# Moving the cached keys forward, the cached values into block 2's value phase, and the sample's chain into block 3's input phase

## The chip, the cores and the metric

The kernel runs on one core of one Trainium2 chip, with one launch. The metric is the device time of that core in microseconds (us). The engines are PE (matrix multiply), DVE (vector), ACT (scalar functions), POOL (which here issues all gathers) and SP (which issues most other transfers). All numbers are float32.

## What is computed

One step of a decoder layer, for a prompt of 512 tokens and for 8 sample tokens, each of which has 4096 cached positions. The layer is attention (two kinds of heads, MLA and FoX), an output projection, and a feed-forward part, PEER, which fetches single experts:

```python
def token_mixers(xn, past, ...):
    proj = jnp.einsum('btd,de->bte', xn, w_in)
    ...                                   # norms, rope, forget gates, cached rows put in front
    o_mla = causal_block_attention((q_nope, q_pe), (k_nope, kpe_all), v_mla, pos, k_pos, ...)
    o_fox = causal_block_attention((fq,), (fk_all,), fv_all, pos, k_pos, ..., c_q=c[:, n_past:], c_k=c)
    mixed = jnp.concatenate([rmsnorm(o_mla...), rmsnorm(o_fox...)], axis=-1)
    return jnp.einsum('bte,ed->btd', mixed, w_o), (ckv, kpe, fk, fv, logf)

def peer_ffn(xn, w_peer_q, peer_sub_keys, peer_u, peer_v):
    q = (x @ w_peer_q) ; s = scores against 128 sub-keys, for 8 heads and two halves
    top 16 of each half, top 16 of their 256 sums -> expert (8 heads x 16 = 128 per token), gate = softmax
    act = gelu(einsum('thkd,td->thk', peer_u[expert], x))
    y   = einsum('thk,thkd->td', gate * act, peer_v[expert])

h = x + token_mixers(rmsnorm(x)) ;  y = h + peer_ffn(rmsnorm(h))
```

Each token thus fetches 128 rows of `peer_u` and 128 rows of `peer_v`, of 1024 numbers each. Each sample token also reads 32 pages of cached keys and 32 of cached values, 128 positions to a page.

## The kernel before

**Stages.** The prompt's 512 tokens are four blocks of 128. The projections and the prompt's own attention come first, until some 560 us. Then each block b has an input phase and a value phase.

In the *input phase* (`u_dots`, `u_phase`) POOL gathers 128 tiles. Tile k holds, for each of the block's 128 tokens on its own partition, the `peer_u` row of its k-th expert. DVE takes the dot product of each tile with the tokens' inputs (line 1325). At the end ACT applies the gelu, DVE multiplies by the gates (1334), PE turns the 128x128 result (`turn_w`, 1854), and DVE writes it to the weights W (1338).

In the *value phase* (`v_phase`) POOL gathers 128 tiles of `peer_v`, tile k with token k's 128 experts on the partitions. PE multiplies each by that token's column of W, in two halves of 512 columns (`half`, line 1863). The second half of token k is issued beside the first of token k+1, unless work from `between` stands between them: then it is issued alone, ahead of that work. `between` maps a token to work that PE does ahead of it, and that work comes ahead of the wait for the token's tile.

**The ring.** All gathered tiles go through `ring`, eight slots, tile q in slot q % 8. POOL issues gathers strictly in order (line 532), each behind a wait until the slot's former tile is used: `u_used` counts DVE's dots, `v_used` the prompt tiles that PE has multiplied, `s_u` DVE's dots of the sample.

**Cached pages.** They are worked in units of four pages, 64 units of keys (pages, `kt_pool` and `kpe_pool`) and 64 of values (`vn_pool`). SP loads them (`load_unit`) into `kbuf`, four slots, a slot free again when PE has counted `k_used`. A key unit is four `score_step`s on PE with ACT's squares between them, and eight units are a chunk that DVE combines (`combine_chunk`). Before the change, key units 0 to 11 stand in block 1's input phase, 12 to 25 in block 1's value phase (`step_beside`: one unit to eight tokens, from token 16), 26 to 63 in block 2's input phase. All eight chunks together make the softmax (`soften_1`, ACT's exp over 4096 columns, `soften_2`). Then value units 0 to 23 stand in block 2's value phase, one to four tokens from token 26, and 24 to 63 in block 3's input phase, where PE runs them one behind the other (`value_units`, matmuls at 1995 and 1999).

**The sample's chain.** Once all value units are in, the eight sample tokens go through heads, output projection (`project_s`), second norm, PEER queries (`queries_s`), sub-key scores and their top experts. Before the change this is on DVE behind block 3's input phase and on PE between tokens of block 3's value phase. Behind that phase come the sample's 16 tiles: POOL gathers eight of `peer_u`, then eight of `peer_v`. For each, `spread_s` on PE (line 2122) repeats a sample token's input over all partitions, DVE takes the dot (1513), and after the gelu PE multiplies the eight `peer_v` tiles (2138). DVE adds (1523) and ACT stores the sample's rows.

**What sets the order.** Every engine runs its own list in the order written by hand; the dictionaries handed to `u_phase` and `v_phase` place work by dot or token number. SP's queue is one list of transfers, with waits between them.

## Time and profile before

| | |
|---|---|
| runs, us | 2481.0, 2420.45, 2468.51; median 2468.51 |
| profiled execution, us | 2406.41, its span 2404.6 |
| instructions | 32036 |
| mean granted clock of PE | 0.860 |
| busy share of the span | PE 73%, DVE 47%, ACT 15%, POOL 52% |
| bytes moved | 784.77 MB, mean 326 GB/s |

The three runs lie 60 us apart, and the profiled execution is below all of them. In the trace, "DMA share" is the mean busy share of the core's 16 DMA engines (it can read slightly over 1), PEclk the clock that was granted to PE, where 1.0 is 2.4 GHz and 0.5 is 1.2 GHz. A PE instruction that is busy may be waiting in the pipeline, so its share is not its use. "Idle before" is the engine's idle time ahead of an instruction and what ended it.

### The profile page before, as it was taken

What the parts mean: (1) busy time and instruction counts of PE and PEld (TensorE: products, weight loads), DVE (VectorE), ACT (ScalarE), POOL (GpSimd) and SP (SyncE); (2) the same over time, 40 slices, a digit from 0 to 9 for tenths busy, and PEclk for the clock granted to TensorE, in tenths of its full rate; (3) what the DMA queues carried; (4) which work ended last, traced back from release to release, by engine and by line L of the source; (5) the groups of instructions that cost most, each with busy time, mean ns of one, the idle gap of its engine ahead of it and who ended that gap; (6) DMA issues with size and microseconds to landing.
All of it is one profiled execution on the core that took longest, in us unless ns stands there. A gap on an engine that the chain in (4) does not pass through costs nothing.

```text
span 2404.6 us, 32036 instructions
## 1 busy us (share of the span) xinstructions
PE 1760.3 (73%) x11231; PEld 701.7 (29%) x11231; DVE 1132.3 (47%) x2727; ACT 355.7 (15%) x761; POOL 1240.2 (52%) x1076
## 2 busy tenths in 40 slices
PE   8998848857777819789998899967774232347768
PEld 2555736522112413233333333411111000011112
DVE  1543788877403776470026655337002555521442
ACT  1223213301000202212122233320000000000000
POOL 0000236656767878465668765346443744724672
PEclk9999869968999959899998999989997555567997
DMA  5104548898999999999999999969999999989995
GB/s 214 30 21 175 187 148 273 288 411 320 346 367 357 346 369 384 367 330 392 399 373 375 399 397 379 347 249 393 403 404 408 405 404 404 404 335 356 346 349 204
DMA packets 258555, 784.77 MB, mean 326 GB/s; under 512 B 36593, under 2 KB 45450, under 8 KB 254938
## 3 DMA queue, kind: packets, MB, share of 16 engines
q0 software_dynamic: 150784, 547.43, 60.4%
q1 hardware_dynamic: 106442, 231.08, 25.9%
q10 hardware_dynamic: 1168, 4.23, 0.5%
q8 instruction: 88, 1.44, 0.2%
q14 instruction: 73, 0.60, 0.1%
HBM read 775.80 MB, written 6.81 MB: 325 GB/s over the span
## 4 chain that ended last, share of the span: by engine, by line
PE 43%; DMA 22%; SPq 12%; issue 9%; DVE 7%; POOL 5%; ACT 1%; another core or an unknown queue 1%; DVEq 0%; ACTq 0%; POOLq 0%
DMA arena<-peer_v,idxT 16%; PE ps L1863 10%; PE ps L1925 9%; SPq L491 8%; PE ps L1549 7%; POOL arena L532 5%; PE ps L1911 3%; SPq L489 3%; DVE arena L1325 2%; DMA arena<-peer_u,eidx 2%; DMA arena<-kpe_pool 2%; PE ps L1941 2%; PE ps L1664 2%; DMA arena<-vn_pool 1%; PE ps L1789 1%
## 5 line engine op out<-in xcount | busy, mean ns | idle before, releaser
L532 POOL DMA_INDIRECT arena<-peer_u,eidx x512 | 669.8, 1308 | 666.7 <-DVE eidx L1238 278.4
L1325 DVE CUSTOM_DVE_ANT_0 arena<-arena 128x1024 f32<-128x1024 f32 x512 | 617.9, 1223 | 694.4 <-DMA arena<-peer_u,eidx 532.2
L532 POOL DMA_INDIRECT arena<-peer_v,idxT x512 | 515.8, 1007 | 448.2 <-PE ps L1863 339.6
L1863 PE MATMUL ps<-arena 128*32 128x512 f32 x2048 | 559.2, 652 | 181.2 <-DMA arena<-peer_v,idxT 144.5
L1925 PE MATMUL ps<-arena 128*128 128x512 f32 x512 | 299.5, 669 | 16.5 <-DMA arena<-kpe_pool 13.6
L1995 PE MATMUL ps<-arena 128*32 128x512 f32 x512 | 108.0, 850 | 219.0 <-DMA arena<-vn_pool 219.0
L1863 PEld LDWEIGHTS ps<-arena 128*32 128x32 f32 x2048 | 95.2, 113 | 560.3 <-DMA arena<-peer_v,idxT 421.7
L838 ACT ACTIVATE arena<-ps 128x512 f32<-128x512 f32 x256 | 150.8, 596 | 435.7 <-PE ps L1925 314.2
L1549 PE MATMUL ps<-arena 128*128 128x512 f32 (+3 forms) x400 | 172.4, 585 | 0.4 <-DVE arena L986 0.4
L1911 PE MATMUL ps<-arena 128*32 128x128 f32 x2048 | 143.5, 285 | 21.8 <-issue 15.5
L1911 PEld LDWEIGHTS ps<-arena 128*32 128x32 f32 x2048 | 69.3, 111 | 117.7 <-issue 104.5
L1925 PEld LDWEIGHTS ps<-arena 128*128 128x128 f32 x512 | 79.6, 195 | 72.8 <-issue 54.8
L1941 PE MATMUL ps<-arena 128*32 128x128 f32 x2048 | 89.4, 286 | 11.8 <-issue 11.6
L1789 PE MATMUL ps<-arena 128*128 128x512 f32 x192 | 90.0, 627 | 7.8 <-issue 5.1
L1549 PEld LDWEIGHTS ps<-arena 128*128 128x128 f32 (+1 forms) x400 | 66.7, 171 | 93.1 <-issue 92.6
L860 ACT ACTIVATE arena<-ps 128x128 f32<-128x128 f32 x32 | 8.9, 278 | 535.6 <-PE ps L1973 380.4
L1995 PEld LDWEIGHTS ps<-arena 128*32 128x32 f32 x512 | 16.0, 125 | 240.5 <-issue 131.1
L1941 PEld LDWEIGHTS ps<-arena 128*32 128x32 f32 x2048 | 64.2, 113 | 65.8 <-issue 51.9
L1664 PE MATMUL ps<-arena 128*128 128x512 f32 x128 | 63.2, 637 | 11.8 <-DVE arena L1114 11.8
L1627 PE MATMUL ps<-con,arena 128*128 128x128 f32 x160 | 29.5, 310 | 44.1 <-ACT arena L675 44.1
L1611 PE MATMUL ps<-arena 96*128 96x128 f32 (+7 forms) x128 | 52.7, 497 | 5.4 <-ACT arena L666 4.5
L1789 PEld LDWEIGHTS ps<-arena 128*128 128x128 f32 x192 | 38.0, 202 | 53.9 <-issue 50.5
(310 smaller groups left out, 1564.1 us busy)
## 6 DMA issues: line engine op xcount, KB each, us to landing
arena<-kt_pool SPq DMA_DIRECT2D x256, 320.0 KB
arena<-vn_pool SPq DMA_DIRECT2D x256, 320.0 KB
arena<-w_q SPq DMA_DIRECT2D x16, 1024.0 KB, 13.6
arena<-w_in SPq DMA_DIRECT2D x8, 1236.0 KB, 16.0
arena<-w_o SPq DMA_DIRECT2D x16, 512.0 KB, 5.1
arena<-w_q SPq DMA_DIRECT2D x4, 2048.0 KB, 11.3
arena<-peer_u,eidx POOLq DMA_INDIRECT x512
arena<-peer_v,idxT POOLq DMA_INDIRECT x512
```

The costliest lines, as they stand in the source:

```text
L491: sp.dma_start(kbuf[:, slot, j, :], src[bass.ds(pg, 1), :, :] .rearrange("a p n -> p (a n)")).then_inc(k_in[slot], 16)
L532: pool.indirect_dma_start(ring[:, q % RING, :], None, table, bass.IndirectOffsetOnAxis(ap=index, axis=0)).then_inc(g[q % RING], 16)
L838: nc.scalar.activation(sqd[:, m % 2, :], ps[:, 2 + m % 2, :], ACT.Square).then_inc(sqd_done, 1)
L1325: V_.tensor_tensor_reduce(rows, rows, x, 1.0, 0.0, ALU.mult, ALU.add, acc[:, k:k + 1]).then_inc(u_used, 1)
L1549: ins = T_.matmul(ps[0:n, i, 0:w], xn[t % 2][:, c, 0:n], win[:, c, 512 * i:512 * i + w], start=(c == 0), stop=(c == DC - 1))
L1664: last = T_.matmul(ps[:, OPB[b] + i, :], mixT[b][:, c, :], wo_ch[c][:, 512 * i:512 * i + 512], start=(c == 0), stop=(c == DC - 1))
L1789: last = T_.matmul(ps[:, RB[b][i], :], xT2[:, c * P:(c + 1) * P], wq[:, c, 512 * i:512 * i + 512], start=(c == 0), stop=(c == DC - 1))
L1863: return T_.matmul(ps[32 * j:32 * j + 32, i, :], W32[:, j, c, :], ring[:, q % RING, 512 * i:512 * i + 512], start=(c == 0), stop=(c == 31) ...
L1911: last = T_.matmul(ps[32 * j:32 * j + 32, 4 + s % 2, 2 * P:3 * P], dcon[:, E_HM + 32 * (4 * par + q):E_HM + 32 * (4 * par + q) + 32], sqd[ ...
L1925: T_.matmul(ps[:, 2 + m % 2, :], wkd[:, q * P:(q + 1) * P], kbuf[:, slot, :, 512:640], start=True, stop=True).then_inc(n_ps, 1)
L1941: T_.matmul(ps[32 * j:32 * j + 32, 4 + s % 2, 0:P], qz[:, c, 2 * j + par, :], kbuf[:, slot, j, c * P:(c + 1) * P], start=(par == 0 and c = ...
L1995: T_.matmul(ps[32 * j:32 * j + 32, 4 + par, :], pTd[:, s % 2, 32 * j:32 * j + 32], kbuf[:, slot, j, 0:512], start=False, stop=True, tile_p ...
```

## The change

- Key units 12 to 31 stand in block 1's value phase, one to six tokens from token 8 on, and only 32 to 63 in block 2's input phase.
- In block 2's input phase, `combine_chunk` stands at other dots, the last at dot 108, with `soften_1` at 112 and `soften_2` at 118. ACT runs its exp ahead of block 2's gelu.
- All 64 value units stand in block 2's value phase, one to every two tokens from token 1 on. SP loads units to the 40th of them ahead of the sample's first weights.
- The sample's chain up to its scores stands in block 3's input phase: on DVE at dots 18 to 65, on PE as a list ahead of `turn_w(3)`. The transfer of the sub-keys waits for `s_op` where it waited for all of block 3's dots. `skT_s` and the small weight tile `w8` have other addresses.
- DVE still takes the sample's top experts behind block 3's dots, beside the value phase. PE turns them at token 70.
- The sample's 16 tiles are gathered between block 3's `peer_v` tiles: eight `peer_u` ahead of token 88's, eight `peer_v` ahead of token 112's. `v_row` gives the numbers in the ring. The prompt tiles 88 to 95 then wait for the sample's dots (`s_u`), and the tiles 112 to 119 for PE's products of the sample's `peer_v` tiles (`s_v_used`, `s_v`).
- PE spreads sample tokens 0 and 1 ahead of token 85, and token k ahead of token 86 + k; it multiplies the sample's tile k ahead of token 112 + k.
- The sample's result is stored ahead of block 3's.

```diff
 CW = PAST // NCH
-K_U1, K_V1, K_U2 = range(0, 12), range(12, 26), range(26, 64)
-V_V2, V_U3 = range(0, 12), range(12, NPG)
+K_U1, K_V1, K_U2 = range(0, 12), range(12, 32), range(32, 64)
+S_U, S_V = 88, 112
 HPG = [4, 2, 1, 1]
...
+
+        def v_row(b, k):
+            return 2 * P * b + P + k + (BD * ((k >= S_U) + (k >= S_V)) if b == NB - 1 else 0)
+
+        S_U_ROW = v_row(NB - 1, S_U - 1) + 1
+        S_V_ROW = v_row(NB - 1, S_V - 1) + 1
...
-            for n in range(NU + 2, NU + 2 * V_U3[2]):
+            for n in range(NU + 2, NU + 40):
                 load_unit(n)
 
             sp.wait_ge(soft_exp, 1)
@@ -510,15 +521,15 @@
                 sp.dma_start(wo_s[c], w_o[:, c, :]).then_inc(swo_in, 16)
             for c in (0, 1, 2, 7):
                 sp.dma_start(wq_s[c], w_q[:, c, :]).then_inc(swq_in, 16)
-            for n in range(NU + 2 * V_U3[2], 2 * NU):
+            for n in range(NU + 40, 2 * NU):
                 load_unit(n)
             sp.wait_ge(k_used, 4 * NPG)
-            sp.dma_start(hs[0:BD, :], x_sample).then_inc(sx_in, 16)
             for c in range(3, DC):
                 sp.dma_start(wo_s[c], w_o[:, c, :]).then_inc(swo_in, 16)
+            sp.dma_start(hs[0:BD, :], x_sample).then_inc(sx_in, 16)
             for c in (3, 4, 5, 6):
                 sp.dma_start(wq_s[c], w_q[:, c, :]).then_inc(swq_in, 16)
-            sp.wait_ge(u_used, P * NB)
+            sp.wait_ge(s_op, 1)
             sp.dma_start(skT_s, sub_keys).then_inc(ssk_in, 16)
...
                 for k in range(P):
                     if b == 1 and k % 8 == 4:
                         gather_logf(k // 8)
-                    if k >= RING:
+                    if b == NB - 1 and k == S_U:
+                        pool.wait_ge(idxT_done, NB + 1)
+                        for j in range(BD):
+                            pool.wait_ge(v_used, P * b + S_U - RING + j + 1)
+                            gather(peer_u, idxS[:, j:j + 1], S_U_ROW + j)
+                    if b == NB - 1 and k == S_V:
+                        for j in range(BD):
+                            pool.wait_ge(v_used, P * b + S_V - RING + j + 1)
+                            gather(peer_v, idxS[:, j:j + 1], S_V_ROW + j)
+                    if b == NB - 1 and S_U <= k < S_U + BD:
+                        pool.wait_ge(s_u, k - S_U + 1)
+                    elif b == NB - 1 and S_V <= k < S_V + BD - 1:
+                        pool.wait_ge(s_v_used, k - S_V + 1)
+                    elif b == NB - 1 and k == S_V + BD - 1:
+                        pool.wait_ge(s_v, 1)
+                    elif k >= RING:
                         pool.wait_ge(v_used, P * b + k - RING + 1)
                     else:
                         pool.wait_ge(u_used, P * (b + 1) + k - RING + 1)
-                    gather(peer_v, idxT[:, gcol(k):gcol(k) + 1], 2 * P * b + P + k)
-            pool.wait_ge(idxT_done, NB + 1)
-            for k in range(BD):
-                pool.wait_ge(v_used, P * NB + k - RING + 1)
-                gather(peer_u, idxS[:, k:k + 1], 2 * P * NB + k)
-            for k in range(BD):
-                pool.wait_ge(s_u, k + 1)
-                gather(peer_v, idxS[:, k:k + 1], 2 * P * NB + BD + k)
-
+                    gather(peer_v, idxT[:, gcol(k):gcol(k) + 1], v_row(b, k))
...
             score_units(K_U2[4:])
-            gelu(2)
-            load_h(2)
             act.wait_ge(soft_max, 1)
             nc.scalar.activation(SA, SA, ACT.Exp, bias=dsm[:, 44:45], accum_out=dsm[:, 36:37])
             nc.scalar.activation(dsm[:, 35:36], dsm[:, 32:33], ACT.Exp, bias=dsm[:, 34:35]).then_inc(soft_exp, 1)
-            copy_probabilities(V_V2)
+            gelu(2)
+            load_h(2)
+            copy_probabilities(range(NPG))
             gate_exp(3)
-            copy_probabilities(V_U3[:4])
             store_y(2)
-            copy_probabilities(V_U3[4:])
-            gelu(3)
-            load_h(3)
...
+            gelu(3)
+            load_h(3)
             gate_exp(4)
+            act.wait_ge(s_u, BD)
+            nc.scalar.activation(acc[:, 0:BD], acc[:, 0:BD], ACT.Gelu).then_inc(s_gelu, 1)
...
+                        120: [lambda: combine_chunk(0)]})
             top_subkeys_of(2)
             top_experts(2)
             open_gates(2)
-            combine_chunk(0)
             combine_chunk(1)
-            u_phase(2, {4: [lambda: decays(0)], 8: [lambda: add_y(1)], 16: [lambda: copy_idxT(2)],
-                        24: [lambda: combine_chunk(2)], 32: [lambda: finish_gates(2)], 40: [lambda: combine_chunk(3)],
-                        56: [lambda: decays(1), total_decay], 64: [lambda: combine_chunk(4)],
-                        90: [lambda: combine_chunk(5)], 114: [lambda: combine_chunk(6)]})
-            combine_chunk(7)
-            soften_1()
-            soften_2()
+            combine_chunk(2)
+            u_phase(2, {4: [lambda: decays(0)], 6: [lambda: combine_chunk(3)], 8: [lambda: add_y(1)],
+                        16: [lambda: copy_idxT(2)], 24: [lambda: finish_gates(2)], 34: [lambda: combine_chunk(4)],
+                        56: [lambda: decays(1), total_decay], 60: [lambda: combine_chunk(5)],
+                        86: [lambda: combine_chunk(6)], 108: [lambda: combine_chunk(7)], 112: [soften_1],
+                        118: [soften_2]})
+            copy_self()
             top_subkeys_of(3)
             top_experts(3)
             open_gates(3)
-            u_phase(3, {8: [lambda: add_y(2)], 16: [lambda: copy_idxT(3)], 32: [lambda: finish_gates(3)]})
...
+            u_phase(3, {8: [lambda: add_y(2)], 16: [lambda: copy_idxT(3)], 18: [sample_heads], 24: [sample_mixture],
+                        28: [sample_mixture_mean], 31: [sample_mixture_scale], 34: [lambda: finish_gates(3)],
+                        36: [sample_mixture_gain], 58: [sample_add_x], 62: [sample_mean], 65: [sample_norm2]})
...
-            add_y(3)
             for k in range(BD):
-                q = 2 * P * NB + k
+                q = S_U_ROW + k
...
+            dve.wait_ge(s_gelu, 1)
+            V_.tensor_tensor(w8[:, 0:64:9], acc[:, 0:BD], dsm[:, 56:64], ALU.mult).then_inc(s_w, 1)
...
+            last.then_inc(s_y, 1)
+            add_y(3)
...
-                i, o = (k - first) // 8, (k - first) % 8
-                if 0 <= i < len(units) and o % 2 == 0:
-                    score_step(units[i], o // 2, i > 0)
+                i, o = (k - first) // 6, (k - first) % 6
+                if 0 <= i < len(units) and o in (0, 2, 3, 5):
+                    score_step(units[i], (0, 2, 3, 5).index(o), i > 0)
...
-            v_phase(1, {}, lambda k: step_beside(K_V1, 16, k))
+            v_phase(1, {}, lambda k: step_beside(K_V1, 8, k))
             turn_idx(2)
             score_units(K_U2)
+            turn_self()
             turn_w(2)
-            values_at = {26 + 4 * i: lambda v=2 * V_V2[0] + i: value_unit(v) for i in range(2 * len(V_V2))}
-            v_phase(2, {20: open_values, **values_at})
+            values_at = {2 + 2 * (v - 1): lambda v=v: value_unit(v) for v in range(1, NU)}
+            v_phase(2, {1: lambda: (open_values(), value_unit(0)), **values_at})
             turn_idx(3)
-            value_units(V_U3)
-            turn_w(3)
...
-            v_phase(3, {4: turn_latents, 8: heads_by_token, 16: lambda: turn_s(mxs[0:BD, :], 1), 22: lambda: project_s(0), 26: lambda: project_s(1),
-                        32: lambda: turn_s(xs2, 2), 40: lambda: queries_s(0, 4), 42: lambda: queries_s(4, 8),
-                        48: turn_queries_s, 54: scores_s, 116: turn_experts_s})
-            for k in range(BD):
-                spread_s(k)
...
+            def values_s(k):
+                if k == 0:
+                    pe.wait_ge(s_w, 1)
+                    pe.wait_ge(s_u, BD)
+                q = S_V_ROW + k
                 pe.wait_ge(g[q % RING], 16 * (q // RING + 1))
                 for i in range(2):
-                    last = T_.matmul(ps[0:BD, i, :], w8[:, 8 * k:8 * k + 8],
-                                     ring[:, q % RING, 512 * i:512 * i + 512], start=(k == 0), stop=(k == BD - 1))
-            last.then_inc(s_v, 1)
+                    last = T_.matmul(ps[0:BD, 4 + i, :], w8_of[k], ring[:, q % RING, 512 * i:512 * i + 512],
+                                     start=(k == 0), stop=(k == BD - 1), skip_group_check=True)
+                last.then_inc(s_v_used if k < BD - 1 else s_v, 1)
+
+            turn_latents()
+            heads_by_token()
+            turn_s(mxs[0:BD, :], 1)
+            project_s(0)
+            project_s(1)
+            turn_s(xs2, 2)
+            queries_s(0, DC)
+            turn_queries_s()
+            scores_s()
+            pe.wait_ge(s_qT, 1)
+            turn_w(3)
+            beside = {70: turn_experts_s, 85: lambda: (spread_s(0), spread_s(1))}
+            for k in range(2, BD):
+                beside[S_U - 2 + k] = lambda k=k: spread_s(k)
+            for k in range(BD):
+                beside[S_V + k] = lambda k=k: values_s(k)
+            v_phase(3, beside)
```

## Rows read from the trace of the kernel before

**Rows 1.** The page: rate by slice, the gathers' queue (packets, MB, share), HBM
```profile
GB/s 214 30 21 175 187 148 273 288 411 320 346 367 357 346 369 384 367 330 392 399 373 375 399 397 379 347 249 393 403 404 408 405 404 404 404 335 356 346 349 204
...
q0 software_dynamic: 150784, 547.43, 60.4%
...
HBM read 775.80 MB, written 6.81 MB: 325 GB/s over the span
```

**Rows 2.** Windows, all engines: length, busy us (instructions), PEclk, DMA share, GB/s
```profile
core 0: us, PE busy (x) PEld busy (x) DVE busy (x) ACT busy (x) POOL busy (x), PEclk, DMA share, GB/s
...
758.00:840.00 82.00, 71.60 (x233) 37.41 (x233) 67.58 (x113) 15.53 (x28) 65.55 (x55) 0.94 0.95 348
...
1081.00:1240.00 159.00, 156.01 (x1350) 59.80 (x1350) 4.33 (x7) 31.05 (x54) 96.61 (x103) 1.00 1.03 396
...
1583.00:1836.00 253.00, 178.28 (x899) 39.14 (x892) 59.59 (x221) 7.79 (x17) 127.88 (x126) 0.93 1.01 390
1836.00:2119.00 283.00, 82.06 (x558) 23.80 (x559) 159.87 (x262) 4.72 (x17) 158.74 (x130) 0.52 1.03 405
...
2362.00:2404.00 42.00, 36.20 (x56) 10.66 (x56) 10.82 (x20) 1.07 (x2) 7.51 (x8) 0.68 0.43 137
```

**Rows 3.** Windows, line 1863 alone (PE and weight loads), the four value phases
```profile
571.00:757.00 186.00, 137.21 (x512) 19.84 (x512) 0.95 0.95 350
1010.00:1241.00 231.00, 129.53 (x512) 26.33 (x512) 0.96 0.99 372
1579.00:1837.00 258.00, 161.68 (x512) 26.89 (x512) 0.92 0.99 385
2152.00:2357.00 205.00, 130.76 (x512) 22.14 (x512) 0.93 0.95 352
```

**Rows 4.** Windows, line 1955 alone (a key unit's last matmuls), block 2's input phase
```profile
1326.00:1395.00 69.00, 3.18 (x68) 1.09 (x60) 0.95 1.03 397
1395.00:1461.00 66.00, 3.58 (x64) 1.24 (x64) 0.97 1.02 384
1461.00:1523.00 62.00, 3.46 (x64) 1.31 (x64) 1.00 1.01 383
```

**Rows 5.** Timeline, block 2: start, length, instruction, idle before and its releaser
```profile
1512.81 0.43 DVE L1356 TENSOR_SCALAR arena<-arena 128x512 f32<-128x512 f32 x1 [15.66 <-ACT arena L852]
...
1517.24 1.22 DVE L1325 CUSTOM_DVE_ANT_0 arena<-arena 128x1024 f32<-128x1024 f32 x1
...
1577.93 0.29 DVE L1334 TENSOR_TENSOR acc<-acc,gate 128x128 f32<-128x128 f32 x1 [38.65 <-ACT acc L813]
...
1579.23 5.51 PE L1863 MATMUL ps<-arena 128*32 128x512 f32 x30 [0.48 <-DVE arena L1338]
...
1583.13 1.20 POOL L532 DMA_INDIRECT arena<-peer_v,idxT  x1 [40.55 <-PE ps L1863]
...
1583.56 4.43 DVE L1375 CUSTOM_DVE_ANT_0 arena<-arena 128x4096 f32<-128x4096 f32 x1
...
1587.76 1.05 PE L1863 MATMUL ps<-arena 128*32 128x512 f32 x4 [3.02 <-DMA arena<-peer_v,idxT]
...
1588.80 3.71 ACT L885 ACTIVATE arena<-arena 128x4096 f32<-128x4096 f32 x1 [9.67 <-DVE arena L1379]
```

**Rows 6.** Timeline, the same columns: value unit, slow row, and the sample's tail
```profile
1837.23 1.06 PE L1995 MATMUL ps<-arena 128*32 128x512 f32 x8
...
2166.93 1.92 PE L1863 MATMUL ps<-arena 128*32 128x512 f32 x4 [1.98 <-DMA arena<-peer_v,idxT]
...
2354.71 1.90 PE L1863 MATMUL ps<-arena 128*32 128x512 f32 x6 [0.94 <-DMA arena<-peer_v,idxT]
...
2362.71 20.84 PE L2122 MATMUL ps<-arena 8*128 8x512 f32 x24 [2.47 <-issue]
...
2385.62 15.36 PE L2138 MATMUL ps<-arena 128*8 128x512 f32 x32 [2.07 <-DVE arena L1520]
...
2402.33 0.54 ACTq L920 DMA_DIRECT2D y_sample<-arena  x1
```

102 lines of the change are left out of this document (56 added, 46 removed).

## The prediction

> **What bounds the kernel now.** I read the page first for the DMA queues [rows 1]. Of 784 MB, 547 go through POOL's gathers: 1,040 expert rows of 0.524 MB and a few log gates. From slice 9 on, the rate stands between 330 and 410 GB/s, so from about 560 us the kernel is mostly a transfer schedule. The change leaves out no byte, so it can win only where the engines are not full, and loses where they become so.
>
> Then the windows by stage, to see how full each one is [rows 2]. Cached units beside gathers run at 396 to 405 GB/s. Gathers alone, with DVE dotting, make 348. The last 42 us make 137. The matmul windows of the value phases [rows 3] give lengths: 186 us for block 0 (rows only), 231 for block 1 (14 key units), 258 for block 2 (24 value units), 205 for block 3 (rows and the sample's chain). Between block 2's value phase and block 3's lie 315 us: block 3's dots, and 40 value units beside them.
>
> **Part 1, six more key units in block 1.** A key unit is 4 x 336 KB = 1.376 MB. Eight tokens and one unit are 5.57 MB, at 396 GB/s 14.1 us. Now six tokens and one unit are 4.52 MB, 11.4 us. 20 units take 228, with 12 for the eight tokens ahead (1.45 each, 186/128), 240 where 231 stand [rows 3]. As DVE's sorting slows POOL in the first 70 us, I take **+12**; the six units' bytes at 396 GB/s bound it above by 21, and nothing gained bounds it below.
>
> **Part 2, block 2's input phase.** It spans 1240 to 1579. Before, the dots end at 1539.3: the 38.65 us of idle time ahead of the multiply at 1577.93 show it, while ACT held the gelu behind PE's key units [rows 5]. Key units run at eight in 62 to 69 us [rows 4] (eight matmuls of this line to a unit), so the 32nd of this phase was done near 1523, 283 after the start. Now combinations stand at dots 34, 60, 86 and 108 and each holds DVE until its eight units are there, as the one at 1512.81 already did for 15.66 us. At the 32nd unit some 12 fewer rows have passed: 6 MB, up to 16 us; I take 10, so 273. Behind it: a combination (4.4, from 1512.81 to the next dot at 1517.24), the softmax's reduction (4.43 plus small steps, about 5.2), 20 dots at 1.22 (24), the rest of the softmax and ACT's last keys (3), gelu and turning (5). Part of this overlaps ACT's 3.71 us exp. Together 41. The value phase opens 314 after the start, where it was 339: **-25**. Bounds: -40 (units bound by transfer, 255 us) and 0 (each gate adding a stall). Value phase 2 starts at 1579 + 12 - 25 = 1566.
>
> **Part 3, all 64 value units in value phase 2.** A value unit is 1.31 MB. With eight rows and four units loaded ahead, there remain 120 rows (62.9 MB), 60 units (78.6) and SP's first sample weights (three chunks of 0.52 and four of 1.05 MB, 5.8): 147 MB. At the 404 GB/s of mixed stretches, 365 us; with a start of 5, the phase ends at 1936, PE being hidden. For two tokens and a unit the engines want 2.36 MB, 5.84 us; PE wants about 4.2 (1.05 overlapped row, two uncovered halves, 1.5 for the unit [rows 5, 6], its transpose) at 2.4 GHz. At 1.2 GHz it would want 8.4 and become the bound; that is a rival.
>
> **Part 4, block 3's input phase.** The 40 units that filled this stretch at 405 GB/s are gone; 348 with dots remains: 55 gathers in 82 us, 1.49 each [rows 2]. Seven rows come early, 121 remain: 181 us at 1.5. SP's further weights (five chunks and four, 6.8 MB), which wait for no slot, add 17, less 4 of slack, and first latency 6. The sample's steps on DVE (some 12 us of work) mostly fit in the 0.28 us that each dot (1.22) leaves free. DVE waits for the projection at dot 58: 32 matmuls at 0.85 are 27 us, the 22 dots before it give 33, so it just hides; without that cover it costs up to 20. Sum 200, from 180 to 225. Dots end at 2136 and value phase 3 starts at 2141, for 2152 before: **-11** in all so far.
>
> **Part 5, value phase 3.** Nearest is block 0's phase: rows alone, DVE sorting at its head, 185 us. The start at the low clock after a thin PE stage adds about 5 (a row is 1.92 there [rows 6], above the transfer's 1.45). Sixteen sample rows at 1.3 add 21. Now the ring. A prompt row 88+j takes the slot of sample u row j, so its gather waits for dot j, which waits for its spread. Spreads 3 to 7 run at tokens 89 to 93, ahead of which PE waits for rows 88 to 92. So three rows are in flight, not eight. I walked through the eight rows with 4.7 us from gather to matmul and 3.4 us of PE a token (two halves and a spread: eight matmuls at 0.43): row 96 lands 13 late. **+13**, from 5 to 27.
>
> The value side is harsher. Row 112+j takes the slot of sample v row j, freed by the product of that row, which PE runs at token 112+j, behind the wait for row 111+j. One row is in flight at a time. From a gather with nothing before it in the queue to PE's matmul is 1587.76 - 1583.13 = 4.63 us [rows 5]; a semaphore on the way adds about 0.3. Then PE does the row's two halves, uncovered, and the next sample product: eight matmuls, 3.4 us at 2.4 GHz, 6.8 at 1.2 (0.43 and 0.85 each; 24 in 20.84 at the low clock, 32 in 15.36 mostly at the high one [rows 6]). A round trip is 8.4 or 11.8. The first hides behind sample rows landing; seven remain: 59 or, with the first at the high clock, 79, where transfer would want 9. Which level? In 1836 to 2119 PE was busy 29% and stayed at 0.52 of the clock [rows 2]. Here it is 40% at the high level. I take the low one, and 4 more for the eight rows behind: **+74**, from +45 to +85.
>
> The Trainium skill, "TensorE: Matmul & The Clock Gate", section "HAM oscillation — how this bites in real kernels", says that bursts of matmuls parted by waits for DMA put the clock back each time, so that each burst starts cold; by it too the low level holds. The Trainium skill, "DMA: Bandwidth & Descriptors", section "Anatomy of one DMA — SWDGE (gpsimd) path", gives a transfer as 2.0 us plus bytes over 436 GB/s, an estimate of 3.2 us for a row; the trace has 4.63 with the issue in it. By the page the seven trips would be 10 us shorter and the end at 2436; by the row it is 2446.
>
> The phase takes 185 + 5 + 21 + 13 + 74 = 298 and ends at 2439; it was 204.
>
> **Part 6, the tail.** From the last prompt matmul (2354.71 + 1.90) to the end were 48 us: spreads, sample dots, gelu, products, an addition [rows 6]. Now there is only block 3's addition (1.3 and its wait) and its 512 KB store, some 7: **-41**.
>
> **Sum.** 2439 + 7 = 2446 against the span of 2404.6: +41, or +1.7%: -11 to the start of value phase 3, +94 in it, -41 behind it. The profiled execution (2406.4) is faster than all three runs, of median 2468.5; the added waits are of fixed length, so I add the same 41: **2510**.
>
> **Rivals.**
> *Tail hidden, rows at pace.* If the gathers of rows 89 to 95 and 113 to 119 overlapped, value phase 3 would be 211 and the end 2359, -46. For it: the last 42 us really ran at 137 GB/s [rows 2]. Against it: the order of waits, read from the code. It decides once the two stalls cost under 41 together; a round trip would have to be under 5 us. That would be 2425 by the median. Chance 0.08.
> *Round trips at the high clock.* Stalls of 13 + 50: end 2422, +17, 2486. For it: the clock stayed high at 70% busy in value phases. Chance 0.2.
> *The chain holds DVE.* In block 3's dots the projection, the weights and the transposes at the low clock come late; ring and POOL stop: +25 on the forecast, 2535. For it: 0.52 of the clock in that stretch [rows 2]; against it: the 0.28 a dot, 36 us in all. Chance 0.15.
> *PE bounds value phase 2.* If a third of the 64 pairs ran at the low clock, 21 x 2.6 = 55 more: 2565. Against it: 0.93 granted in 1583 to 1836 with PE 70% busy. Chance 0.1.
> *The move does nothing.* Units could starve in value phase 2 as SP issues late, and end beside block 3's dots as before; the queue orders them all first, so they can't. Chance 0.02, the time unchanged.
>
> **From this to the numbers.** The forecast itself holds 0.45, own range 2490 to 2530. The range goes from 2445 (half of the first rival, and the noise of the runs, which is 60 us wide) to 2560. 2% is 49 us, about what a measurement of this kernel can tell from no change. Faster than that: most of the noise on the first rival, 0.05. Slower: the last two rivals and a third of the forecast, 0.39. Within: 0.56.
>
> **What would show it.** In the changed trace: value phase 2 of about 370 us at 400 GB/s; dots of block 3 in about 200 at 350; value phase 3 near 300; seven gathers 10 to 12 us apart near its end at a clock of 0.5, with DMA under 150 GB/s; 7 us behind the last matmul. Gathers there under 6 us apart, or input phase 3 over 230 us, would prove me wrong.

## The result and the profile after

The changed kernel takes 2504.89 us (median of four runs, 2499.67 to 2556.82), where the kernel before took 2444.48 (median of four, 2399.1 to 2481.0). The ratio is 1.036, with a 95% interval of 1.024 to 1.049: slower. Ratios, here and below, count only executions within 1.5% of their kernel's fastest (here also two more of the changed kernel, 2472.64 and 2505.3 us), so they are not the quotient of the medians, which is 1.025. The forecast was 2510, 1.7% slower, and it gave 0.56 to a change within 2% and only 0.39 to a larger loss.

The first profiled execution of the changed kernel took 2556.82 us, with a pause in block 1 (last section), so the stages are read from the next profile of the same kernel (first experiment). Its windows, all engines, with the columns of [rows 2]:

```profile
core 0: us, PE busy (x) PEld busy (x) DVE busy (x) ACT busy (x) POOL busy (x), PEclk, DMA share, GB/s
1006.00:1258.00 252.00, 247.94 (x2270) 95.94 (x2271) 64.11 (x225) 52.92 (x93) 137.81 (x144) 0.98 1.00 376
...
1258.00:1594.00 336.00, 259.45 (x2830) 108.29 (x2823) 190.78 (x312) 95.70 (x162) 192.55 (x142) 0.87 0.92 340
1594.00:1988.00 394.00, 251.44 (x1572) 77.36 (x1572) 58.00 (x216) 9.06 (x33) 127.74 (x128) 0.82 1.01 390
1988.00:2204.00 216.00, 35.74 (x173) 12.07 (x169) 161.56 (x279) 8.99 (x20) 160.95 (x128) 0.59 0.93 343
2204.00:2360.00 156.00, 118.54 (x385) 20.19 (x385) 60.38 (x224) 2.01 (x3) 93.85 (x95) 0.88 0.89 330
2360.00:2404.00 44.00, 36.22 (x103) 6.46 (x101) 4.01 (x10) 0.21 (x1) 24.35 (x26) 0.89 0.77 282
2404.00:2486.00 82.00, 40.28 (x91) 6.49 (x92) 1.28 (x2) 0.00 (x0) 16.86 (x18) 0.69 0.38 131
```

The first row is value phase 1, the second block 2's input phase, the third value phase 2, the fourth block 3's input phase; the last three are value phase 3. The stages beside those of before ([rows 3] and the stretches between them):

| stage, us | before | forecast | after |
|---|---|---|---|
| start of value phase 1 | 1011 | 1011 | 1006 |
| value phase 1 | 230 | 242 | 253 |
| block 2's input phase | 338 | 314 | 335 |
| value phase 2 | 258 | 370 | 394 |
| block 3's input phase | 315 | 205 | 216 |
| value phase 3 | 204 | 298 | 282 |
| behind it | 48 | 7 | 5 |
| span | 2404.6 | 2446 | 2491.5 |

So the end comes 87 us later, where 41 were forecast. Value phase 3 and the tail together, where the forecast saw the loss, went as it said (+35, forecast +53). The rest of the loss, 52 us, stands ahead of them, where the forecast had a gain of 11.

The place of the first forecast loss is seen in POOL's timeline of this profile, around the sample's tiles (start, length, instruction, idle before and its releaser):

```profile
2353.08 0.93 POOL L543 DMA_INDIRECT arena<-peer_v,idxT  x1 [11.99 <-DVE acc L1553]
2360.34 0.94 POOL L543 DMA_INDIRECT arena<-peer_v,idxT  x1 [6.33 <-DVE acc L1553]
2366.03 0.94 POOL L543 DMA_INDIRECT arena<-peer_v,idxT  x1 [4.74 <-DVE acc L1553]
...
2406.91 0.93 POOL L543 DMA_INDIRECT arena<-peer_v,idxT  x1 [0.30 <-issue]
2419.00 0.94 POOL L543 DMA_INDIRECT arena<-peer_v,idxT  x1 [11.15 <-PE ps L2175]
2426.05 0.94 POOL L543 DMA_INDIRECT arena<-peer_v,idxT  x1 [6.12 <-PE ps L2175]
2434.19 0.94 POOL L543 DMA_INDIRECT arena<-peer_v,idxT  x1 [7.20 <-PE ps L2175]
2441.93 0.94 POOL L543 DMA_INDIRECT arena<-peer_v,idxT  x1 [6.80 <-PE ps L2175]
2452.59 0.94 POOL L543 DMA_INDIRECT arena<-peer_v,idxT  x1 [9.72 <-PE ps L2175]
2460.82 0.94 POOL L543 DMA_INDIRECT arena<-peer_v,idxT  x1 [7.30 <-PE ps L2175]
2468.86 0.94 POOL L543 DMA_INDIRECT arena<-peer_v,idxT  x1 [7.10 <-PE ps L2175]
2470.10 0.94 POOL L543 DMA_INDIRECT arena<-peer_v,idxT  x1 [0.30 <-issue]
```

Line 543 is the gather, 1553 the sample's dot, 2175 the product of a sample tile. After 2406.91 each prompt row waits for a product that frees its slot: seven gathers take 62 us, and then, with no such wait, they follow every 1.24. PE's timeline shows what lies between two of them (line 1902 is a prompt row's matmul, 2175 a sample tile's product):

```profile
2430.23 1.06 PE L1902 MATMUL ps<-arena 128*32 128x512 f32 x1 [4.51 <-DMA arena<-peer_v,idxT]
2430.24 1.88 PE L2175 MATMUL ps<-arena 128*8 128x512 f32 x2
...
2438.27 1.06 PE L1902 MATMUL ps<-arena 128*32 128x512 f32 x1 [4.42 <-DMA arena<-peer_v,idxT]
...
2446.05 3.62 PE L1902 MATMUL ps<-arena 128*32 128x512 f32 x4 [4.46 <-DMA arena<-peer_v,idxT]
2449.47 2.85 PE L2175 MATMUL ps<-arena 128*8 128x512 f32 x4
```

A round trip: from the gather's start at 2426.05 to the matmul at 2430.23, 4.2 us; PE's eight matmuls (1902 and 2175 in turn), 3.6 us; 0.3 to the next gather at 2434.19. That is 8.1. Five of the seven trips are like it, 7.0 to 8.2 us. In the other two, at 2412.99 and at 2446.05, the four matmuls of line 1902 run first and those of 2175 behind them. PE then takes 6.3 us in the second, and its trip is 10.7; the first trip is 12.1, as its gather also lies behind eight of the sample's.

### The profile page after: what moved, and what is told of

It reads as the page before. It is cut to its first block, busy times and chain, and to the rows that moved or that the text cites. A ratio compares the mean times of both kernels' runs of the same rounds, so it can differ in the third digit from the quotient of the medians.

```text
span 2555.0 us, 32038 instructions
## 1 busy us (share of the span) xinstructions
PE 1788.7 (70%) x11231; PEld 720.8 (28%) x11231; DVE 1129.0 (44%) x2727; ACT 355.4 (14%) x761; POOL 1197.8 (47%) x1076
## 4 chain that ended last, share of the span: by engine, by line
PE 48%; DMA 21%; issue 11%; DVE 8%; SPq 5%; POOL 3%; another core or an unknown queue 2%; ACT 2%; DVEq 0%; ACTq 0%; POOLq 0%
PE ps L1964 11%; PE ps L1902 9%; DMA arena<-peer_v,idxT 9%; DMA arena<-vn_pool 8%; PE ps L1588 6%; PE ps L1950 4%; DVE arena L1341 4%; PE ps L1828 4%; POOL arena L543 3%; DMA arena<-peer_u,eidx 3%; PE ps L1980 3%; SPq L502 2%; PE ps L1703 2%; SPq L500 2%
## 5 line engine op out<-in xcount | busy, mean ns | idle before, releaser
L543 POOL DMA_INDIRECT arena<-peer_u,eidx x512 | 638.7, 1247 | 677.3 <-DVE eidx L1254 278.8
L543 POOL DMA_INDIRECT arena<-peer_v,idxT x512 | 506.7, 990 | 650.9 <-PE ps L1902 404.1
L1902 PE MATMUL ps<-arena 128*32 128x512 f32 x2048 | 587.4, 665 | 144.8 <-DMA arena<-peer_v,idxT 122.2
L1964 PE MATMUL ps<-arena 128*128 128x512 f32 x512 | 310.8, 692 | 6.1 <-issue 4.4
L1902 PEld LDWEIGHTS ps<-arena 128*32 128x32 f32 x2048 | 109.7, 118 | 495.9 <-DMA arena<-peer_v,idxT 351.5
L1950 PE MATMUL ps<-arena 128*32 128x128 f32 x2048 | 156.4, 292 | 56.2 <-issue 42.6
L2036 PE MATMUL ps<-arena 128*32 128x512 f32 x512 | 89.9, 741 | 141.1 <-DMA arena<-vn_pool 139.4
L1950 PEld LDWEIGHTS ps<-arena 128*32 128x32 f32 x2048 | 70.8, 112 | 161.4 <-issue 140.9
L1964 PEld LDWEIGHTS ps<-arena 128*128 128x128 f32 x512 | 82.2, 201 | 66.8 <-issue 64.6
L1980 PE MATMUL ps<-arena 128*32 128x128 f32 x2048 | 95.5, 285 | 7.3 <-issue 7.2
L1828 PE MATMUL ps<-arena 128*128 128x512 f32 x192 | 91.6, 636 | 8.7 <-ACT arena L777 8.7
L1980 PEld LDWEIGHTS ps<-arena 128*32 128x32 f32 x2048 | 68.2, 113 | 60.3 <-issue 47.1
L1703 PE MATMUL ps<-arena 128*128 128x512 f32 x128 | 63.2, 637 | 11.8 <-DVE arena L1130 11.8
L2036 PEld LDWEIGHTS ps<-arena 128*32 128x32 f32 x512 | 13.0, 117 | 177.7 <-DMA arena<-vn_pool 90.7
```

Source lines behind the costliest of these rows:

```text
L543: pool.indirect_dma_start(ring[:, q % RING, :], None, table, bass.IndirectOffsetOnAxis(ap=index, axis=0)).then_inc(g[q % RING], 16)
L1703: last = T_.matmul(ps[:, OPB[b] + i, :], mixT[b][:, c, :], wo_ch[c][:, 512 * i:512 * i + 512], start=(c == 0), stop=(c == DC - 1))
L1828: last = T_.matmul(ps[:, RB[b][i], :], xT2[:, c * P:(c + 1) * P], wq[:, c, 512 * i:512 * i + 512], start=(c == 0), stop=(c == DC - 1))
L1902: return T_.matmul(ps[32 * j:32 * j + 32, i, :], W32[:, j, c, :], ring[:, q % RING, 512 * i:512 * i + 512], start=(c == 0), stop=(c == 31) ...
L1950: last = T_.matmul(ps[32 * j:32 * j + 32, 4 + s % 2, 2 * P:3 * P], dcon[:, E_HM + 32 * (4 * par + q):E_HM + 32 * (4 * par + q) + 32], sqd[ ...
L1964: T_.matmul(ps[:, 2 + m % 2, :], wkd[:, q * P:(q + 1) * P], kbuf[:, slot, :, 512:640], start=True, stop=True).then_inc(n_ps, 1)
```

## The experiments

Every ratio is to the kernel before, run beside it on the same chip, with a 95% interval. The medians of the kernel before lay between 2404 and 2444 from chip to chip, so kernels are compared by their ratios. All kernels here do the whole computation. "After" in a diff means the changed kernel.

### The changed kernel again

No edit.

> The changed kernel once more, for a second profile. The first one had a pause of POOL in block 1's input phase and is 50 us longer than the other runs. My theory (two serial stretches in block 3's value phase make the change slower): value phase 3 again near 290 us, with rows 92 to 95 about 7 us apart and rows 113 to 119 about 8 us apart, whatever the total, which should be near 2500. Rival (the loss sits in the earlier stages, above all in block 1's and 2's input phases, which were 37 us later than forecast in the first profile): value phase 3 is then no longer than 270 in this profile, or value phase 3 starts after 2200.

Measured: 1.032 (1.028 to 1.037), median 2477.48 against 2403.96. Its stages are those of the table above. Value phase 3 is the 282 us that the theory wants (near 290), with the seven gathers 8.9 apart in the mean, while rows 92 to 95 stand 3.7 to 7.3 apart, less than the 7 expected. One condition of the rival holds too: the phase starts at 2204, behind 2200. Both parts of the loss are there. The two results agree within their intervals; this one is used below, being the narrower.

### The eight products together

```diff
-            for k in range(BD):
-                beside[S_V + k] = lambda k=k: values_s(k)
+            beside[S_V] = lambda: [values_s(k) for k in range(BD)]
```

PE multiplies all eight sample `peer_v` tiles ahead of token 112. The order of gathers and their waits are untouched; each of the slots is only freed in the order in which the ring asks for it.

> One edit: PE multiplies all eight of the sample's peer_v tiles ahead of token 112, not one ahead of each token from 112 to 119. The tiles are then used in the order in which they lie in the ring, and up to eight gathers are in flight. Same work, same bytes. My theory: seven round trips of 8 us (56) become seven transfers of 1.3 (9), so 45 us less than the changed kernel, near 2458. Rival (the stretch is bound by PE at the low clock, not by the order): the eight products and sixteen halves still take 8 x 6.8 = 54 us at the low clock, and under 10 us is won.

Measured: 1.015 (1.010 to 1.020). POOL's timeline of this kernel, the rows that wait for the products:

```profile
2405.89 0.94 POOL L543 DMA_INDIRECT arena<-peer_v,idxT  x1 [0.49 <-PE ps L2175]
2407.33 0.94 POOL L543 DMA_INDIRECT arena<-peer_v,idxT  x1 [0.50 <-PE ps L2175]
2408.75 0.94 POOL L543 DMA_INDIRECT arena<-peer_v,idxT  x1 [0.48 <-PE ps L2175]
2410.17 0.94 POOL L543 DMA_INDIRECT arena<-peer_v,idxT  x1 [0.49 <-PE ps L2175]
```

They still wait for line 2175, but 0.5 us and not 7: the gathers come every 1.43. Value phase 3 takes 225 us where it took 282. The ratio fell by 1.7%, some 42 us (expected 45). So the interleaving of products with tokens is what made the gathers go one at a time, and it is half of the whole loss.

### The spreads together

```diff
-            for k in range(2, BD):
-                beside[S_U - 2 + k] = lambda k=k: spread_s(k)
+            beside[S_U] = lambda: [spread_s(k) for k in range(2, BD)]
```

> One edit: PE spreads sample tokens 2 to 7 ahead of token 88, not one ahead of each token from 88 to 93. My theory: the gathers of rows 91 to 95 no longer wait for the rows before them; in the changed kernel's profile they were issued 13.1, 7.3, 7.3, 7.3 and 5.7 us apart, 41 us where five transfers take 7; the six spreads one behind the other, with a dot between, take 6 x 3.1 = 19 us, so 15 to 25 less than the changed kernel, near 2480. Rival (PE at the low clock is the bound, spreads of 3.5 us each whoever waits): six spreads and sixteen halves still stand in line, and under 8 us is won.

Measured: 1.029 (1.023 to 1.034), from 1.032; the intervals overlap. Alone, this edit is not told from none by the time; 0.4% is some 9 us, where 15 to 25 were expected. The stage tells more. Value phase 3 of this kernel, all engines:

```profile
2231.00:2499.00 268.00, 188.47 (x578) 34.94 (x578) 65.98 (x235) 1.84 (x4) 134.72 (x138) 0.83 0.76 278
```

It is some 15 us shorter than the 282 of the changed kernel.

### Both together

Both diffs above.

> Both edits, products together ahead of token 112 and spreads together ahead of token 88. My theory: the two stretches are separate in time, so their gains add: 60 to 70 us less than the changed kernel, near 2438, and value phase 3 near 225 us. That is within 1% of the kernel before, as the rest of the change should leave it 10 to 20 us ahead. Rival (the loss is in earlier stages): the gains come, but the kernel stays over 30 us behind the kernel before.

Measured: 1.002 (0.996 to 1.009), 3.0% or some 72 us less than the changed kernel, where 60 to 70 were expected. Against the kernel with only the products together it is 1.3% less, 30 us, where alone the spreads counted for 0.4%; both have intervals of half a per cent to either side. By the stage they count for less: value phase 3 takes 216 us, 9 less than with only the products together. So they are worth 9 us here and 15 alone, in one profile each, and the forecast of 13 lies between. The windows of the two kernels for all of value phase 3, columns as above, this one first and the changed kernel second:

```profile
2202.00:2418.00 216.00, 175.42 (x578) 32.45 (x574) 65.48 (x230) 1.80 (x3) 136.14 (x138) 0.90 0.93 345
```
```profile
2204.00:2486.00 282.00, 195.03 (x578) 33.14 (x578) 65.67 (x234) 2.21 (x4) 135.06 (x139) 0.83 0.72 265
```

The same 578 matmuls and the same bytes; with the sample's work in ring order the rate is 345 GB/s, near the 350 of block 0's rows alone [rows 3]. The two serial stretches are worth 3.0 of the 3.2%. What is left is no proof that the rest of the change is free: this kernel's value phase 3 and the 5 us behind it are 31 us shorter than the 252 before, and its value phase 3 starts 49 later than before.

### The gates of block 2 later

The kernel with both together, and the combinations of key chunks (line 1372) later among block 2's dots:

```diff
-   34: [lambda: combine_chunk(4)], ... 60: [lambda: combine_chunk(5)],
-   86: [lambda: combine_chunk(6)], 108: [lambda: combine_chunk(7)], 112: [soften_1], 118: [soften_2]
+   48: [lambda: combine_chunk(4)], ... 80: [lambda: combine_chunk(5)],
+   106: [lambda: combine_chunk(6)], 121: [lambda: combine_chunk(7)], 122: [soften_1], 127: [soften_2]
```

> On top of both orders mended (products together, spreads together), one more edit: in block 2's input phase the combinations of key chunks 4 to 7 stand at dots 48, 80, 106 and 121 (were 34, 60, 86, 108), the softmax's two parts at 122 and 127 (were 112, 118). In the changed kernel's second profile DVE stood 29.4, 11.5, 16.9 and 27.1 us idle before these four. Theory A (the gates stand too early; that is why block 2's input phase gained nothing over the kernel before): the four waits sum to under 40 us, the phase is 15 to 25 us shorter, ratio to the kernel before 0.992 to 0.996. Rival (the phase is bound by PE's key units at 7 to 8 us each, whatever DVE does): the waits fall, but the softmax's tail is longer behind the last unit, and the time stays within 8 us of the kernel without this edit (ratio 1.002).

DVE's timeline of the changed kernel has these waits in block 2's input phase:

```profile
1358.73 0.43 DVE L1372 TENSOR_SCALAR arena<-arena 128x512 f32<-128x512 f32 x1 [29.42 <-ACT arena L870]
...
1421.43 0.43 DVE L1372 TENSOR_SCALAR arena<-arena 128x512 f32<-128x512 f32 x1 [11.49 <-ACT arena L870]
...
1487.69 0.43 DVE L1372 TENSOR_SCALAR arena<-arena 128x512 f32<-128x512 f32 x1 [16.91 <-ACT arena L870]
...
1555.28 0.43 DVE L1372 TENSOR_SCALAR arena<-arena 128x512 f32<-128x512 f32 x1 [27.11 <-ACT arena L870]
```

That is 84.9 us. The kernel with later gates has no wait at the first two of them, and these at the others:

```profile
1498.66 0.43 DVE L1372 TENSOR_SCALAR arena<-arena 128x512 f32<-128x512 f32 x1 [24.75 <-ACT arena L870]
...
1562.97 0.43 DVE L1372 TENSOR_SCALAR arena<-arena 128x512 f32<-128x512 f32 x1 [36.81 <-ACT arena L870]
```

That is 61.6 us. The time did not follow: 1.005 (1.002 to 1.008) from 1.002 (0.996 to 1.009). Value phase 2 starts 327 us after value phase 1's end, where it was 338 and 335; those 8 to 12 us are within what block 2's input phase differs from profile to profile (with the early gates 316 to 341, with the later ones 327 and 334). My theory, that the early gates cost time, fell in its ratio (0.992 to 0.996), though the waits fell only to 61.6 and not under the 40 that it wanted; the rival, no gain beyond 8 us, holds. It fits that the gates only choose where DVE waits and the last key unit ends the phase, but this isn't shown by itself.

### The keys as before

The kernel with both together, and the keys' part undone: 14 key units in value phase 1 and 38 in block 2's input phase, gates and ACT's order as in the kernel before, and the value units at tokens 14 to 125 of block 2 rather than 1 to 127.

```diff
-K_U1, K_V1, K_U2 = range(0, 12), range(12, 32), range(32, 64)
+K_U1, K_V1, K_U2 = range(0, 12), range(12, 26), range(26, 64)
...
```

> Both orders mended, and the keys undone: 14 key units in block 1's value phase and 38 in block 2's input phase, combinations and softmax where the kernel before has them, ACT's gelu ahead of the exp; the first value unit then stands at token 12 of block 2's value phase and all 64 up to token 125. Theory A (moving six key units forward costs block 1's value phase 23 us and gives block 2's input phase nothing): from block 1's value phase to block 2's 569 us as in the kernel before, where the kernel with moved keys has 592, so 15 to 25 us less than that kernel, ratio 0.992 to 0.996. Rival (the bytes must go through somewhere; value units bunched behind token 12 cost in block 2's value phase what is won ahead): the ratio stays within 0.004 of 1.002.

Measured: 1.002 (0.999 to 1.005), just as with the keys forward, and as the rival had it; theory A wanted 0.992 to 0.996. Value phase 1 is back to 226 us, the input phase behind it takes 346 and value phase 2 takes 400, 6 more than with the keys forward. (The profiled execution took 2451.96, with a median of 2416.38, and has the pause of the last section in block 1, ahead of these stages.) So moving the keys forward neither wins nor loses anything that these runs can tell.

### A quarter of the values back in block 3

The kernel with later gates; value units 48 to 63 beside block 3's dots, and the sample's steps on DVE at dots 52 to 99.

```diff
-            values_at = {2 + 2 * (v - 1): lambda v=v: value_unit(v) for v in range(1, NU)}
+            values_at = {2 + (8 * (v - 1)) // 3: lambda v=v: value_unit(v) for v in range(1, 48)}
...
```

> On top of the later gates: 48 value units in block 2's value phase (three to eight tokens) and the last 16 in block 3's input phase, with the sample's steps on DVE at dots 52 to 99 (were 18 to 65). Theory (block 3's input phase moves only 343 GB/s with gathers alone, so its free 60 GB/s over 215 us can carry 13 of the 21 MB): block 2's value phase is some 50 us shorter, block 3's input phase 20 to 30 longer, together 20 to 30 us less than the kernel with later gates. Rival (a late sample chain pushes PE's queries behind the dots, and the value phase waits for it): block 3's value phase starts more than 15 us behind the last dot, and the time is the same or longer.

Measured: 0.999 (0.995 to 1.003), from 1.005. The windows from the start of value phase 2 to the start of value phase 3, first of this kernel, then of the one with later gates:

```profile
1604.00:2198.00 594.00, 284.59 (x1743) 87.70 (x1743) 220.71 (x499) 18.68 (x54) 273.95 (x256) 0.70 0.99 383
```
```profile
1583.00:2193.00 610.00, 294.39 (x1744) 91.76 (x1746) 220.76 (x500) 18.54 (x54) 286.46 (x256) 0.73 0.98 374
```

The same work in 16 us less, and the rate in block 3's input phase rises from 343 to 369 GB/s, with SP's transfers beside POOL's gathers. In the eight profiles with all 64 units in value phase 2 this stretch takes 604 to 611 us, so the gain is 11 to 18, under the 20 to 30 expected. Value phase 2 is 55 shorter, block 3's input phase 39 longer. By the ratio the gain is 0.6%, some 14 us, but the two intervals just overlap. So about 1 us for a unit is read from the profiles, on these 16 units; the sample's steps on DVE moved with them.

### The sample's tiles behind block 3

The changed kernel, but with all 16 sample tiles behind the prompt's rows, as before the change.

```diff
-S_U, S_V = 88, 112
+S_U, S_V = 128, 128
...
```

> Only the sample's rows undone: its 16 tiles come behind block 3's 128, as in the kernel before; everything else is the changed kernel. Theory A (the rows between tokens cost more than the tail that they hide; the forecast put 13 + 74 + 21 of them against 41): the tail is 49 us again, value phase 3 some 195, so 244 where the changed kernel had 287: ratio 1.010 to 1.018, 35 to 45 us less than the changed kernel and 15 to 35 more than the one with both orders mended. Rival (the sample's rows were never the trouble, the two orders merely shift waits): the time is that of the changed kernel, 1.032.

Measured: 1.009 (1.004 to 1.013), just under the 1.010 to 1.018 expected, and 2.3% under the changed kernel. Its windows, value phase 3 and what is behind it:

```profile
2179.00:2364.00 185.00, 137.73 (x514) 19.86 (x514) 54.10 (x214) 0.42 (x2) 125.97 (x128) 0.98 0.97 362
2364.00:2413.00 49.00, 40.25 (x65) 12.14 (x64) 12.65 (x22) 1.49 (x2) 10.90 (x12) 0.72 0.48 167
```

Three prices come out of it. Rows alone take 185 us, the forecast's base to the microsecond. Sixteen tiles between tokens, in ring order, add 31 to the phase (216) and take 44 from the tail: a gain of 13 us by the stages and 0.65% by the ratios, whose intervals overlap. The same tiles between tokens out of ring order add 97. And the sample's chain, out of value phase 3, shortened that phase by 19 (204 to 185).

### Only the rows between tokens, in ring order

The kernel before, with only the sample's rows moved: eight `peer_u` ahead of token 116's row and eight `peer_v` ahead of token 124's, and PE's work for each eight in one piece.

```diff
+S_U, S_V = 116, 124
...
-                        48: turn_queries_s, 54: scores_s, 116: turn_experts_s})
+                      42: lambda: queries_s(4, 8), 48: turn_queries_s, 54: scores_s, 106: turn_experts_s,
+                      S_U: lambda: [spread_s(k) for k in range(BD)],
+                      S_V: lambda: [values_s(k) for k in range(BD)]}
...
```

> The kernel before with one part of the change alone, in ring order: keys, values and the sample's chain stand where the kernel before has them; PE turns the sample's experts at token 106 (was 116), the eight peer_u tiles are gathered ahead of token 116's tile and spread together ahead of it, the eight peer_v tiles ahead of token 124's and multiplied together ahead of it. From the rows so far: 16 tiles in ring order cost value phase 3 some 31 us (216 against 185) and hide 44 of the tail's 49. Theory: 204 + 31 = 235 in value phase 3, tail 5, so 13 us less than the kernel before, ratio 0.993 to 0.997, and the fastest of all so far. Rival (DVE's top experts are not ready at token 106, or the gelu and the weights behind the last dot are not ready at token 124, eight tokens on, and PE stands): value phase 3 over 245 us, ratio 0.998 or more.

Measured: 0.995 (0.990 to 1.000), the lowest ratio of the study, and within what was expected. Its interval ends just at no change and overlaps that of the 0.999 above. Its value phase 3, all engines:

```profile
2192.00:2429.00 237.00, 189.44 (x745) 45.86 (x745) 75.52 (x258) 8.33 (x20) 134.21 (x136) 0.88 0.90 335
```

Phase and tail take 237 and 5 us, where before they took 204 and 48: 11 less, 0.46% of the span, against 0.51% by the ratio. It gains by what the change was partly about, the tail; and it is the smallest part of the edit. The rates inside it show the same limit once more, milder: at 2387.93 to 2404.99 six gathers come 3.41 us apart, each behind a sample dot, as a spread takes PE 3.4.

## Why the prediction was right, and where its steps failed

**The sign, the place and the mechanism held.** The forecast said slower by 41 us through two serial stretches in value phase 3, and the experiments that put the same work in ring order take back 3.0 of the 3.2%. That the time itself agrees to 5 us, 2504.89 for 2510, is luck. The forecast added its 41 us to a median of 2468.5, while in the result the kernel before had 2444.48: the sum was about half of what was measured (+87 between the profiles, 3.2 or 3.6% by the ratios), the base was 24 too high, and the two errors cancel. The larger share of its chances lay on a change within 2%, which did not come. The first rival is off by small slips: 46 us under 2468.5 are 2422.5, not 2425, and it wins once the two stalls cost under 46, not 41.

**Part 5, value phase 3: 298 forecast, 282 measured.** The seven gathers went one by one, at 131 GB/s in the last 82 us (forecast: under 150). The usual round trip was 8.1 us, against 11.8 forecast and 8.4 in the rival with the high clock. It came out near that rival's number, and for another reason. The low clock was forecast rightly: over the last 82 us the granted clock is 0.69, but while the eight matmuls run it is 0.50 to 0.58 in five of the seven trips and 0.63 and 0.70 in the others. What was mis-sized is PE's share: in five trips line 1902 and line 2175 run in pairs, one pair every 0.85 us, so the eight matmuls took 3.6 us where they were counted one behind the other at 6.8. In the trip where they did run one behind the other it took 10.7, near the forecast (last section). The way from gather to matmul took 4.2, counted 4.63 plus 0.3. The seven trips took 62 us, where the transfer alone wants 10 (7 x 1.45): 52, near the 50 of that rival and below the 74 of the forecast; the stage itself is 57 shorter once the products stand together. The Trainium skill, "DMA: Bandwidth & Descriptors", section "Anatomy of one DMA — SWDGE (gpsimd) path", would give 3.2 for a tile, as an estimate; with the 0.94 of the issue ahead of it that is 4.1, and the trace has 4.2.

The stall on the u side was walked through at 13 and bounded by 27. The gathers stood 12.9, 7.3, 5.7, 3.7 and 3.7 us apart here (in the first profile of the changed kernel 13.1, 7.3, 7.3, 7.3 and 5.7). By the ratios the experiments price it at 0.4% alone and 1.3% beside the other, 10 to 30 us; by the length of value phase 3 at 15 and 9. So the forecast's size holds, and the ratios are too coarse to contradict it.

**Part 6, the tail: -41 forecast, -44 measured.** Behind the last prompt matmul stand one addition and one store.

**Part 2, block 2's input phase: this step failed.** The forecast took 25 us from it; 4 came, and over the eight profiles of kernels with the keys forward from 3 lost to 22 won (316 to 341 us, for 338 before). What follows the 32nd unit was right (41 forecast; from 1553 to 1594 it is 41). What failed is the time of that unit: 273 us after the start forecast, 295 measured. The windows of its last matmuls (line 1994), whose columns are those of [rows 4], show it:

```profile
1258.00:1326.00 68.00, 3.52 (x40) 1.33 (x40) 0.84 0.96 351
1326.00:1395.00 69.00, 3.37 (x64) 1.22 (x64) 0.91 0.88 307
1395.00:1461.00 66.00, 3.37 (x64) 1.22 (x64) 1.00 1.03 391
1461.00:1523.00 62.00, 3.61 (x56) 1.25 (x56) 0.89 0.99 375
```

At eight matmuls to a unit the 32 units take 9.2 us each. Before, the same line has 248 matmuls in the 283 us to 1523, 31 units at 9.1: my "32nd near 1523" was a unit early, and the units went no faster with fewer rows beside them. And the gates leave holes in the transfer. All engines, the stretches around two of the waits:

```profile
1340.00:1360.00 20.00, 19.56 (x247) 8.45 (x246) 1.20 (x3) 8.57 (x15) 0.00 (x0) 1.00 0.70 211
1360.00:1540.00 180.00, 165.35 (x1894) 69.90 (x1892) 105.26 (x169) 57.22 (x100) 104.57 (x74) 0.96 1.00 376
1540.00:1560.00 20.00, 13.27 (x178) 5.83 (x174) 4.52 (x8) 7.00 (x12) 0.00 (x0) 0.93 0.30 113
```

In the two short ones POOL gathers nothing, as DVE waits for keys and the ring is full, and the keys alone move 211 and then 113 GB/s. In the first of them PE is busy for 19.56 of 20 us at the full clock and the keys come no faster, so there it is PE that sets their pace; from 1360 to 1540 it is busy for 92% and the transfers are full as well. The forecast held the units to be bound by their share of the transfer alone. That PE bounds them over the whole phase is read from these rows and wasn't tested by itself.

**Part 1, value phase 1: +12 forecast, +23 measured.** PE is busy 247.94 of 252 us in it at 0.98 of the clock: again a phase full on both. The sum counted only bytes (at 396 GB/s; the phase ran at 376), and its upper bound of +21 was of bytes too. Over the eight profiles with the keys forward the phase takes 252 to 259, so 22 to 29 more than before. [rows 2] had PE at 156.01 of 159 in the second part of that phase before, which I read only as a rate.

**Part 3, value phase 2: 370 forecast, 394 measured.** It moved 394 x 390 = 153.7 MB, and 147 had been counted; about 4 of the missing 7 are the seven `peer_u` tiles of block 3 that go ahead at the phase's end: the forecast took them off part 4 and didn't add them here. The rate was 400 GB/s only in the middle, 369 in the first 46 us and 304 in the last 28. Seven MB are 17 us, and the lower mean rate is 14. The rival in which PE bounds it is out: PE was busy for 251 of 394 us, with the DMA share at 1.01, though the granted clock fell to 0.82 from 0.93.

**Part 4, block 3's input phase: 205 forecast, 216 measured.** The rate was 343 with 348 forecast, so this is mostly bytes and the ends of the stretch. The chain did not hold DVE: 161.56 busy us in 216. Parts 3 and 4 together give 610 for 573 before, of which at least 11 to 18 is the rate lost in moving units out of block 3 (measured on 16 units; the change moved 40, and the others were not tried) and some 17, by its bytes, the 6.8 MB of sample weights, which before were loaded beside value phase 3. The forecast had counted both and still came to 575, which is only 2 more than before: 24 of the 35 missing are in part 3, 11 in part 4.

**The whole.** Against the forecast, part 1 gave 11 more, part 2 gave 21 more, parts 3 and 4 gave 35 more, parts 5 and 6 gave 19 less; and value phase 1 started 5 earlier. That is 43, against the 46 between 2446 and 2491.5.

## What to carry to other kernels

In a ring with two kinds of tiles, a slot is free only when its consumer's turn comes, so the consumer has to run in the order of the gathers: the same sixteen tiles cost 31 us in ring order and 97 out of it, at no difference in bytes or instructions. Before work is moved to a stretch "because the transfers are the bound", read PE's busy time of that stretch too, since a phase can be full on both. A stretch of gathers alone runs below the rate of one where a second queue also transfers (343 beside dots and 362 in a phase of rows, for 400 here), so moving the second queue's work out of it makes it shorter by less than its bytes.

## What the runs showed beside this

**Two products run side by side on PE, where they write different partitions.** The prompt row's matmul (128 x 32 weights) and the sample tile's (128 x 8) start within 0.03 us of each other and repeat every 0.85 us as a pair, at a granted clock of 0.50. The trips that lack this are those of tokens 112 and 116, in all three profiles that interleave rows and products. By the kernel's line 1902, token k's result goes to 32 partitions of `ps` from 32 x (k % 4) on, so to 0 to 31 for these two tokens, and the sample's products go to 0 to 7. There the eight matmuls take 5.3 to 6.3 us, not 2.6 to 3.6.

**A pause in PE's instruction flow.** In the changed kernel's first profile (2555 us), PE's matmuls in block 1's input phase come singly for some 60 us, with idle time that nothing in the profile ends:

```profile
930.06 0.37 PE L1994 MATMUL ps<-arena 32*32 32x128 f32 x1 [1.05 <-issue]
939.94 0.65 PE L1950 MATMUL ps<-arena 128*32 128x128 f32 x6 [9.51 <-issue]
941.42 0.37 PE L1950 MATMUL ps<-arena 128*32 128x128 f32 x1 [0.83 <-issue]
943.53 0.37 PE L1950 MATMUL ps<-arena 128*32 128x128 f32 x1 [1.74 <-issue]
```
```profile
core 0: us, PE busy (x) PEld busy (x) DVE busy (x) ACT busy (x) POOL busy (x), PEclk, DMA share, GB/s
900.00:960.00 60.00, 19.00 (x91) 7.03 (x92) 49.97 (x88) 2.39 (x4) 46.90 (x44) 0.56 0.98 371
960.00:1000.00 40.00, 39.05 (x436) 16.67 (x436) 0.00 (x0) 12.59 (x22) 1.31 (x2) 0.88 0.75 230
```

PE has 19 busy us in 60, while the transfers are full (0.98 of the DMA engines); then it catches up, and DVE and POOL stand still. This profile's value phase 1 starts at 1053, against 1006 in the other of the same kernel. Two more profiles have the same pause: with the spreads together PE is busy for 7.4 of 40 us from 911 on and value phase 1 starts at 1038, with the keys as before for 10.6 of 40 from 915 on and it starts at 1047. In the other eight it starts between 999 and 1014. The last experiment has singles in block 2, where PE's idle time that nothing ends is 54 us in an input phase of 383; the kernel before had 22 in 338. So in the profiles at least, the differences of 40 us between executions arise in the key stretches. What PE waits for was not tried. That the loading of its instructions is crowded out by the transfers is only a guess; in the profile's `q8 instruction` queue no packet moves from 920 to 960 in the first profile and four do in the other, which fits it but would also follow from fewer instructions run.
